# The high part of the experts' transposed activations: from VectorE to ScalarE

### Which function is being tuned?

```python
def swiglu(h, wg, wu, wd):
    return (jax.nn.silu(h @ wg) * (h @ wu)) @ wd

def moe_swiglu(h, router, wg, wu, wd):
    ...
    comb = jnp.einsum('nk,nke->ne', gates, jax.nn.one_hot(top_i, N_EXPERTS, dtype=jnp.float32))
    out = jnp.zeros(t.shape, jnp.float32)
    for e in range(N_EXPERTS):
        out = out + comb[:, e:e + 1] * swiglu(t, wg[e], wu[e], wd[e]).astype(jnp.float32)
```

### What was edited?

ScalarE now makes the fp32r copy ATH of the transposed activations. It waits for the transposes (t_ps), copies 128x256 elements from PSUM and raises ath_done. In its order of work the copy stands behind the cast of the "d" slab, and ahead of the copy of the rows (m == 5), of the cast of the gathered tokens (m 26 and 29) and of the cast of the next "a" slab. VectorE waits for ath_done alone and makes ATL. Nothing else is changed: the arithmetic, the tiles and the other waits are the same.

```diff
+            def round_activations(i, u):
+                act.wait_ge(t_ps, i * UNITS + (u + 1))
+                src = bank[u % 2][:, 0:2 * SLOTS].rearrange("p (j s) -> p j s", j=2)
+                nc.scalar.copy(ATH[:, :, :], src).then_inc(ath_done, 1)
+
...
                         high_part(i, n)
                     if m % 3 == 1 and (m > 1 or not alone):
                         silu(i, m // 3 - 1, alone)
+                    if m % 3 == 2 and (m > 2 or not alone):
+                        round_activations(i, m // 3 - 1)
                     if m == 5 and not alone:
                         rows_out(i - 1)
                         act.wait_ge(ye_done, i)
...
                 high_part(i, MOE_SLABS)
                 silu(i, UNITS - 1)
+                round_activations(i, UNITS - 1)
                 act.wait_ge(mm_used, i * MOE_SLABS + MOE_SLABS)
...
             def activations(i, u):
 
-                dve.wait_ge(t_ps, i * UNITS + (u + 1))
                 src = bank[u % 2][:, 0:2 * SLOTS].rearrange("p (j s) -> p j s", j=2)
-                nc.vector.tensor_copy(ATH[:, :, :], src).then_inc(ath_done, 1)
                 dve.wait_ge(ath_done, i * UNITS + (u + 1))
                 TT(ATL[:, :, :], src, ATH[:, :, :].bitcast(F32), ALU.subtract).then_inc(at_done, 1)
```

### Where does the old version spend its time?

How to read it: one execution, slowest core, us unless ns; L and a number is a source line. 1 busy time by engine, 2 the same in 40 slices (tenths; PEclk the granted TensorE clock), 3 DMA queues, 4 the chain that set the end, 5 groups by cost and what they waited for, 6 DMA issues and landing times.

```text
span 1500.5 us, 18918 instructions
## 1 busy us (share of the span) xinstructions
PE 1450.1 (97%) x6892; PEld 1165.2 (78%) x6892; DVE 1209.6 (81%) x1225; ACT 867.8 (58%) x771; POOL 86.3 (6%) x95
## 2 busy tenths in 40 slices
PE   8999899998999999999999999999999999999996
PEld 6674899996675578888888878888878888888874
DVE  6953566642764699999999989999989999999996
ACT  4152434331233477777777767777767777677763
POOL 1410000002320110000000000000000000001000
PEclk9999999999999999999999999999999999999999
DMA  9353455551232399999999989999999999999991
GB/s 369 111 170 126 169 188 179 191 186 57 85 113 85 126 394 386 368 386 385 370 384 391 372 329 401 362 378 395 358 351 379 378 368 386 385 360 391 420 373 48
DMA packets 70495, 437.25 MB, mean 291 GB/s; under 512 B 7376, under 2 KB 15600, under 8 KB 19968
## 3 DMA queue, kind: packets, MB, share of 16 engines
q1 hardware_dynamic: 67328, 425.42, 74.1%
q10 hardware_dynamic: 1728, 6.29, 1.1%
q0 software_dynamic: 1344, 4.26, 0.7%
HBM read 424.90 MB, written 11.04 MB: 291 GB/s over the span
## 4 chain that ended last, share of the span: by engine, by line
PE 87%; DVE 7%; ACT 2%; issue 2%; DMA 1%; POOL 1%; SPq 0%; DVEq 0%; ACTq 0%; POOLq 0%
PE bank L820 39%; PE bank L808 19%; PE bank L752 9%; PE bank L732 4%; PE bank L706 4%; PE bank L500 3%; PE bank L507 2%; DVE WL L1688 2%; PE bank L853 2%; PE bank L558 1%; DMA CST<-consts 1%; ACT WH L1124 1%; PE bank L543 1%; PE bank L637 1%; DVE SCR L1460 0%
## 5 line engine op out<-in xcount | busy, mean ns | idle before, releaser
L1688 DVE TENSOR_TENSOR WL<-RING,WH 128x2048 fp32r<-128x2048 f32 x336 | 767.7, 2289 | 64.0 <-ACT WH L1124 56.8
L1124 ACT CAST WH<-RING 128x2048 fp32r<-128x2048 f32 x336 | 643.7, 1916 | 262.1 <-PE bank L820 192.1
L820 PE MATMUL bank<-WH,XGH 128*128 128x512 f32 x896 | 360.4, 402 | 7.6 <-issue 6.8
L820 PE MATMUL bank<-WH,XGL 128*128 128x512 f32 x896 | 351.7, 393 | 0.0
L820 PE MATMUL bank<-WL,XGH 128*128 128x512 f32 x896 | 351.5, 392 | 0.0
L820 PEld LDWEIGHTS bank<-WH,XGH 128*128 128x128 f32 x896 | 169.1, 189 | 40.7 <-issue 7.7
L820 PEld LDWEIGHTS bank<-WH,XGL 128*128 128x128 f32 x896 | 169.1, 189 | 36.1
L820 PEld LDWEIGHTS bank<-WL,XGH 128*128 128x128 f32 x896 | 169.3, 189 | 32.1
L808 PE MATMUL bank<-WH,ATH 128*128 128x512 f32 x448 | 138.3, 390 | 1.4 <-DVE ATL L1683 1.4
L808 PE MATMUL bank<-WL,ATH 128*128 128x512 f32 x448 | 138.1, 389 | 0.0
L808 PE MATMUL bank<-WH,ATL 128*128 128x512 f32 x448 | 138.0, 389 | 0.0
(11 more groups left out here) (250 smaller groups left out, 1429.3 us busy)
## 6 DMA issues: line engine op xcount, KB each, us to landing
RING<-w_moe SPq DMA_DIRECT2D x336, 1024.0 KB, 6.9
RING<-w_trunk SPq DMA_DIRECT2D x57, 1024.0 KB, 4.8
xg_scratch<-CST SPq DMA_DIRECT2D x8, 512.0 KB, 6.6
XT<-xg_scratch SPq DMA_DIRECT2D x7, 512.0 KB, 7.4
y_scratch<-YE ACTq DMA_DIRECT2D x7, 512.0 KB, 5.8
GB<-g_post ACTq DMA_DIRECT2D x4, 512.0 KB, 4.6
PAR<-params SPq DMA_DIRECT2D x1, 1920.0 KB, 13.6
CST<-consts SPq DMA_DIRECT2D x1, 1028.0 KB, 15.4
```

The source lines that it names most:

```text
L820: t = nc.tensor.matmul(bank[u % 2][0:SLOTS, :], x_[:, kt, :], w_[:, k, :], start=kt == 0 and o == 0, stop=kt == KT - 1 and o == 2)
L1124: nc.scalar.copy(WH[:, (n - 1) % NSPLIT, :], RING[:, (BASE_MOE + n - 1) % NSLOT, :]).then_inc(wh_done, 1)
L1688: TT(WL[:, (n - 1) % NSPLIT, :], RING[:, (BASE_MOE + n - 1) % NSLOT, :], WH[:, (n - 1) % NSPLIT, :].bitcast(F32), ALU.subtract).then_inc(s ...
```

### What were the times without the change?

| what | value |
|---|---|
| median of 3 executions | 1502.97 us (1502.41 to 1504.41) |
| profiled execution | 1502.31 us, span 1500.5 us |
| TensorE (PE) busy | 1450.1 us, 97% of the span |
| VectorE (DVE) busy | 1209.6 us, 81% |
| ScalarE (ACT) busy | 867.8 us, 58% |
| DMA | 437.25 MB, mean 291 GB/s |
| casts of expert slabs, L1124 on ACT | 336 of 1916 ns |
| rests of expert slabs, L1688 on DVE | 336 of 2289 ns |
| share of the chain that ended last | PE 87%, DVE 7%, ACT 2% |

### Faster or slower?

Change in run time: +0.45%.

| | before | after |
|---|---|---|
| median of 5 executions | 1502.41 us (1500.71 to 1504.41) | 1509.95 us (1507.63 to 1511.72) |
| ratio | | 1.0045, 95% interval 1.003 to 1.006 |
| profiled execution, its span | 1502.31 us, 1500.5 us | 1507.63 us, 1505.8 us |

The medians differ by 7.5 us; the interval of the ratio stands for 4.5 to 9.0 us, so the changed kernel is slower, by half a per cent. In the changed file the new copy has line 1125, the cast 1129 (before 1124), the result rows 1141 (1136), ATL 1689 (1683) and the slab's rest 1694 (1688).

What follows compares the result with a forecast made beforehand. The prediction took TensorE to bound the expert stage. Stalls of about 0.9 us for each of 7 experts gave 6.2 us more, so 1509.2 us, range 1505.5 to 1512.5.

Steps and rivals of the forecast that it cites:

- TensorE is the bound, so VectorE's saved time is worth nothing by itself: Expert stage: TensorE units repeat every 8.41 us without gap, so the 0.4 us VectorE loses per unit gains nothing.
- Ordinary units hide the copy: Ordinary units: copy of about 0.35 us; the slab is ready at 1023.8, before TensorE wants it at 1024.72.
- The delay of the cast at the result rows: Once per expert, copy and result rows come behind the transposes: cast at 1012.95 instead of 1011.48.
- The slack in front of TensorE: Slab after the result rows: its rest ends at 1017.15 to 1017.2, set against TensorE's start on it at 1016.31.
- a stall of 0.9 us: Slab after the result rows, once per expert: TensorE waits about 0.9 us for VectorE's subtraction.
- The spots where VectorE holds TensorE up: First expert and last expert's sums: times move by some tenths of a microsecond in both directions.
- The forecast of 6.2 us: Whole kernel: 7 experts times a stall of 0.9 us gives 6.2 us more.
- Nothing is recovered later: Units after each stall: they hide their work again but win back none of the lost time.

### Why was the prediction right, and which term was too small?

**The main cause.** Once per pair of neighbouring experts, ScalarE copies the finished result rows just ahead of the cast of the next "a" slab. The change put the new copy ahead of those rows, and the copy waits for TensorE's transposes. Rows, store issue, cast and VectorE's rest of the slab all slid behind the transposes, and TensorE stalled for that slab. In the trace of the changed kernel seven units take 9.42 to 9.65 us instead of 8.41, 8.2 us together. With the high part of the activations in those seven units alone given back to VectorE the kernel took 1501.4 us (the changed kernel had taken 1509.95 us), against 1503.0 us for the kernel before run beside it, and the seven units took 8.41 us. With all copies on ScalarE but the one in these units put behind the result rows and the issue of their store, the kernel took 1502.3 us.

**TensorE is the bound, so VectorE's saved time is worth nothing by itself: right, but for the first and the last expert.** VectorE's busy time fell from 1209.6 to 1169.6 us, and no unit of the six experts between became shorter by it.

**Ordinary units hide the copy: right.** In one such unit of the changed kernel the copy starts at 1004.74, the cast it holds back ends at 1006.93, the rest of the slab at 1009.25, and TensorE begins to load the slab's first weights at 1009.79. With 105 of the 112 copies on ScalarE no loss was left.

**The delay of the cast at the result rows, forecast as 1.47 us: right.** From the start of TensorE's slab ahead of the transposes to the cast it was 3.59 us before (1007.89 to 1011.48) and 5.01 us after (1010.18 to 1015.19), so 1.42 us. Most of it is the wait: with the wait alone added to the kernel before, the cast slid by 1.21 us and the seven units lost 6.7 us; with a like copy into a spare buffer added instead, and no wait, it slid by 0.28 us and they lost 0.4 us; with the copy behind the rows it slid by 0.20 us and they lost 0.2 us.

**The slack in front of TensorE (how late the slab's rest may come before TensorE loses time), taken as about 0.6 us: too large; this is the term that was mis-sized.** The forecast had a stall of 0.9 us from the moment at which TensorE's first product of the slab is counted in the chain, 1016.31 in the trace of before. But what waits for the slab is the load of the first weights, and in the trace of before that began earlier, in the timeline of the weight loads and that of the products:

```profile
1015.92 0.19 PEld L820 LDWEIGHTS bank<-WH,XGH 128*128 128x128 f32 x1
```

```profile
1015.69 0.62 PE L808 MATMUL bank<-WH,ATL 128*128 128x512 f32 x2
```

It ran while the last products of the slab before still did. A slab that comes after 1015.92 already loses time. After the changed kernel's stall, load and product start together; the load's queue had stood idle for 1.31 us, the products' for 0.89:

```profile
1019.48 0.19 PEld L820 LDWEIGHTS bank<-WH,XGH 128*128 128x128 f32 x1 [1.31 <-DVE WL L1694]
1019.48 0.50 PE L820 MATMUL bank<-WH,XGH 128*128 128x512 f32 x1 [0.89 <-DVE WL L1694]
```

So the idle time of the products is what the forecast called the stall, but a unit loses 0.3 us more: in the chain the twelve products behind the stall take 3.02 us (1019.48 to 1022.50) instead of 2.72. That fits a first load that is no longer hidden behind earlier products; no run takes the 0.3 us apart further.

The Trainium skill, "TensorE: Matmul & The Clock Gate", section "Step-by-step: what each phase is for", says that TensorE can pull a weight load ahead of matmuls that are still in flight. The trace agrees: 1015.92 lies within the two products that start at 1015.69 and take 0.62 us.

The measured slack is the difference of delay and loss, from intervals of the same place: 1.42 less 1.19 (9.60 less 8.41) is 0.23 us with the change, 1.21 less 1.01 is 0.20 with the wait alone, 0.28 less 0.08 is 0.20 with the work alone. So a stall is the cast's delay less 0.2 us, 1.2 us for six of the seven and not 0.9. The last took 1.0: there the cast begins 0.2 us sooner behind the transposes already in the kernel before (0.84 us after their start, against 1.02 to 1.07), and the slack is 0.4 us.

**The spots where VectorE holds TensorE up, forecast as some tenths in both directions: the first expert was undersized.** There two units fell by 0.46 us each, 9.00 to 8.54 and 9.49 to 9.03, most of it since the chain that ended last ran there through VectorE's copy (0.34 us, starting at 531.37 and at 548.00) and now does not; 0.9 us were won in every kernel in which ScalarE makes the high parts of that expert, and in no other. In the last expert the units from the 105th to the last took 58.49 instead of 58.41 us. Two of them became 0.15 us shorter and two 0.22 us longer; ahead of the longer ones the chain of the changed kernel runs from the transposes through ScalarE's copy to the cast, so the late cast took back what VectorE saved.

**The sum.** The seven stalls, less the first expert's gain, plus the last expert's loss, 8.2 less 0.9 plus 0.1, is 7.4 us by the traces; the medians differ by 7.5. That these two agree so closely is chance, since whole spans carry more: two pairs of traces of the kernel before and the changed one differ by 5.3 and 9.6 us. The forecast of 6.2 us (7 times 0.89) came out near in part by luck: seven stalls each taken 0.3 us too small and the 0.9 us gain left out have opposite signs. **Nothing is recovered later: right**, the unit after each stall takes 8.41 us again (8.45 once, as in the kernel before).

### What carries over to other kernels?

Price a moved instruction by what it waits for and by what stands behind it in its new queue, at every place of the loop: 105 harmless copies and seven that waited ahead of other work made one slower kernel. Where such an instruction shares its place with independent work, put that work first; here this took the stalls from 8.2 to 0.2 us. The engine that is fed wants its operand when its weights begin to load, so slack is read against the first weight load that waits, not against the first product. Here that load reads the rounded slab alone, which ScalarE had ready at 1017.11, 2.37 us before it began; the kernel has it wait for VectorE's rest of the slab. Whether a wait split in two would pay was not run: the second product, 0.23 us behind the first in a steady stream, needs the rest.

### What did the runs show of the hardware that was not expected?

- A ScalarE copy of 128x256 elements from PSUM to fp32r is recorded with 372 ns, but the next instruction starts 0.26 to 0.27 us after it (1013.16 to 1013.42, 1011.53 to 1011.79). Recorded durations overlap in a queue, so the delay is to be read from starts.
- Where the loop over the experts goes round (a turn), the profile shows waits that nothing releases ("issue", up to 4.1 us on the weight load's queue in the kernel before). At the second turn of that trace twelve products then take 4.60 us instead of 2.72, with a mean granted clock of 0.76 from 1119 to 1126 us, that is part of the time at the lower of the two levels, 1.2 GHz. The stalls of 1.2 us had no such effect: the granted clock was 1.00 from 1018 to 1024 us of the changed kernel.
- The two turns together took 43.6 and 46.2 us in two traces of the same changed kernel. The clock is a good part of it. In the first trace the twelve products behind the idle time took 4.56 and 4.60 us, at a mean granted clock of 0.72 (878 to 884 and 1123 to 1129 us); in the second they took 5.48 us at both turns, at 0.50, 1.2 GHz throughout (881 to 887 and 1127 to 1133 us), 1.8 of the 2.6 us. With the copy put behind the result rows they took 3.01 and 3.00 us, at 1.00 (879 to 885 and 1121 to 1127 us), though the products had stood idle for 3.27 and 2.75 us before. Why the clock fell in one execution and not in another stays open. In the traces with the wait alone and with the work alone the turns took 46.3 us, and whether these edits add to them or chance does was not settled.
